# Attention with its queries on partitions, a recurrent branch whose chunks overlap, and the modulation rows of both layers made inside that branch

**Trace summary.** The page is one execution under the profiler, slowest core; times in us unless marked ns, Lnnn a source line. Parts: engine busy times, 40 slices in busy tenths (PEclk is TensorE's granted clock), DMA queues, the critical chain, the costliest instruction groups (busy, mean ns, idle before and its releaser), DMA issues.

```text
span 3986.3 us, 49590 instructions; the slowest of 8 cores (3944.6 to 3986.3 us)
## 1 busy us (share of the span) xinstructions
PE 2815.7 (71%) x17486; PEld 1683.0 (42%) x17486; DVE 1791.6 (45%) x4304; ACT 752.1 (19%) x1267; POOL 537.4 (13%) x658
## 2 busy tenths in 40 slices
PE   3785454758988887888953743637788888888880
PEld 2234111335655555555522311325555555555540
DVE  0229444854433433433563254765433333334465
ACT  2014353501110010111114332321111101110102
POOL 1210222011111111111013011011111111111103
PEclk9678666767898999999986866969989999999995
DMA  9540002579999999999953003559999999999962
GB/s 203 73 90 9 6 0 43 146 140 174 174 174 176 174 173 177 174 174 177 172 85 67 0 0 65 94 126 172 176 173 173 176 174 174 176 175 174 175 115 85
DMA packets 122807, 516.72 MB, mean 130 GB/s; under 512 B 14107, under 2 KB 53449, under 8 KB 73033
## 3 DMA queue, kind: packets, MB, share of 16 engines
q0 software_dynamic: 104944, 461.01, 68.8%
q1 hardware_dynamic: 17625, 52.53, 3.9%
HBM read 936.70 MB, written 21.00 MB: 240 GB/s over the span
## 4 chain that ended last, share of the span: by engine, by line
DMA 43%; PE 29%; DVE 10%; issue 7%; ACT 6%; POOL 3%; DVEq 0%; POOLq 0%; ACTq 0%; SPq 0%
DMA wslot<-moe_w 39%; PE ps L878 5%; PE ps L892 4%; PE ps L827 4%; PE ps L871 4%; PE ps L627 3%; DMA wslot<-mod_w 2%; POOL xres L1438 2%; PE ps L460 1%; PE ps L750 1%; ACT ffn_xn L442 1%; DVE ffn_xn L433 1%; DVE hit L1209 1%; PE ps L641 1%; DVE xc L1098 1%
## 5 line engine op out<-in xcount | busy, mean ns | idle before, releaser
L878 PE MATMUL ps<-xgT,wslot 128*128 128x256 bf16 x4096 | 607.3, 298 | 308.2 <-DMA wslot<-moe_w 308.2
L1288 DVE TENSOR_TENSOR hid<-silu,ps 128x256 bf16<-128x256 f32 x512 | 215.7, 421 | 1049.9 <-ACT silu L1017 1049.9
L878 PEld LDWEIGHTS ps<-xgT,wslot 128*128 128x128 bf16 x4096 | 428.2, 106 | 414.8 <-issue 335.1
L871 PE MATMUL ps<-xgT,wslot 128*128 128x256 bf16 x4096 | 597.4, 295 | 4.5 <-ACT xgT L1009 2.7
L1017 ACT ACTIVATE silu<-ps 128x256 f32<-128x256 f32 x512 | 196.7, 384 | 1873.6 <-PE ps L878 1873.6
L827 PE MATMUL ps<-yg,selT 128*128 128x512 bf16 x2048 | 503.4, 383 | 41.7 <-DVE xres L1252 20.5
L1252 DVE SCALAR_TENSOR_TENSOR xres<-xres,ps 128x512 f32<-128x512 f32 x576 | 390.7, 687 | 275.1 <-PE ps L827 274.4
L892 PE MATMUL ps<-wslot,hid 128*128 128x512 bf16 x2048 | 493.2, 386 | 18.6 <-DVE hid L1288 18.6
L269 POOL DMA_DIRECT2D wslot<-moe_w x384 | 207.2, 540 | 2042.5 <-PE ps L871 1083.3
L871 PEld LDWEIGHTS ps<-xgT,wslot 128*128 128x128 bf16 x4096 | 429.4, 106 | 99.6 <-issue 8.5
L827 PEld LDWEIGHTS ps<-yg,selT 128*128 128x128 bf16 x2048 | 190.4, 98 | 300.1 <-issue 125.6
(11 more groups left out here) (242 smaller groups left out, 2762.1 us busy)
## 6 DMA issues: line engine op xcount, KB each, us to landing
wslot<-moe_w POOLq DMA_DIRECT2D x384, 1024.0 KB, 38.5
wslot<-mod_w POOLq DMA_DIRECT2D x24, 1024.0 KB, 24.7
xst<-x_in SPq DMA_DIRECT2D x4, 2048.0 KB, 12.8
xres<-x_in SPq DMA_DIRECT2D x16, 512.0 KB, 4.0
xm_rows<-xm_tok SPq DMA_DIRECT2D x32, 256.0 KB, 2.9
y<-xres SPq DMA_DIRECT2D x16, 512.0 KB, 2.6
wslot<-w_in POOLq DMA_DIRECT2D x5, 1024.0 KB, 23.1
kv_out<-kvst SPq DMA_DIRECT2D x16, 256.0 KB, 2.0
```

The source lines that it names most:

```text
L871: mm = e.matmul(ps[b][:, 0:256], wslot(p1)[:, dc, fc * 128:(fc + 1) * 128], xgT[e_ % 2][:, dc, :], start=dc == 0, stop=dc == KC - 1)
L878: mm = e.matmul(ps[b][:, 256:512], wslot(p3)[:, dc, fc * 128:(fc + 1) * 128], xgT[e_ % 2][:, dc, :], start=dc == 0, stop=dc == KC - 1)
L1288: e.tensor_tensor(out=hid[fg % 2][:, fc, :], in0=s1[fc % 2], in1=ps[4 + fc % 2][:, 256:512], op=ALU.mult).then_inc(msem['hid'], 1)
```

**Starting point.**

| what | value |
|---|---|
| median of 3 runs | 4010.67 us (3987.53 to 4013.63) |
| the profiled execution | 3987.89 us; its span 3986.3 us, slowest of 8 cores (3944.6 to 3986.3) |
| busy share of the span | PE 71%, DVE 45%, ACT 19%, POOL 13% |
| chain that ended last | DMA 43%, PE 29%, DVE 10%, issue 7%, ACT 6%, POOL 3% |
| of it, expert weights | DMA wslot<-moe_w 39% |
| mean DMA rate | 130 GB/s written |

**Reference program.**

```python
m = silu(c) @ mod_w[l] + mod_b[l]                  # six vectors of 1024: m[0] .. m[5]
h = x * (1 + m[1]) + m[0]
if l == 0:
    q, k, v, xr, xg = split(h @ ab_in_w)           # 4 query heads, 2 kv heads of 128, xr and xg 512 wide
    att = sink_softmax(q k^T * scale) v            # 256 context keys, and own keys within +-128
    xc = centred_conv(xr, 4 taps)                  # recurrent branch, forward and backward
    r, i = sigmoid(block_diag(xc, wa)), sigmoid(block_diag(xc, wx))
    a = exp(-8 * r * softplus(-lam)); u = sqrt(1 - a^2) * i * xc
    hf, hb = scan(h = a*h + u), both directions
    o = concat(att, (hf + hb) * gelu(xg)) @ ab_out_w
else:
    u, v = split(gelu(h @ sgu_in_w + b))
    o = (u * (spatial_w @ layer_norm(v) + spatial_b)) @ sgu_out_w
x = layer_norm(ALPHA * x + m[2] * o)
x = layer_norm(ALPHA * x + m[5] * moe(x * (1 + m[4]) + m[3]))   # 16 experts, each picks its top tokens
```

**Change tried.** Attention: the probabilities become the stationary operand and the values the moving one, with a column of ones as column 129, so that queries lie on partitions and the sum is one column of the result. VectorE divides with one small reciprocal per step, TensorE turns the result back with two transposes, and ScalarE copies it to `attT`.

Recurrent branch: the convolution and projections of chunk c+1 are issued inside chunk c, the four xr banks stay filled so that ScalarE makes the middle tap and bias from PSUM, and GpSimd's arithmetic goes to VectorE and ScalarE.

Modulation: the stages that made rows m[2] to m[4] before the projections and before layer 1's output projection are gone, as is that of layer 1's columns. Their 16 pieces go through slots 4 and 5 during the recurrent branch; a row is made on one partition, has its bias added, is stored to memory and is loaded back to all partitions later. The weights of the projections then have slots of their own from the start, and those of layer 1's output projection are issued ahead of the spatial mixer.

```diff
-        for i in range(2):
+        for i, s in ((0, 4), (1, 0)):
             for h in range(2):
-                piece(f'modc0_{i}_{h}', mod_w[0], i * 1024 + h * 512, 512, 2 * i + h)
-        for i, s in ((2, 0), (3, 2), (4, 0)):
-            for h in range(2):
-                piece(f'modr0_{i}_{h}', mod_w[0], i * 1024 + h * 512, 512, s + h)
+                piece(f'modc0_{i}_{h}', mod_w[0], i * 1024 + h * 512, 512, s + h)
         piece('w_q', w_in, 0, 512, 2)
         piece('w_qsw', w_in, 2048, 512, 3)
         piece('w_kv', w_in, 512, 512, 0)
@@ -229,24 +229,24 @@
         piece('w_xg', w_in, 1536, 512, 3)
         piece('w_out0_0', ab_out_w, 0, 512, 0)
         piece('w_out0_1', ab_out_w, 512, 512, 1)
+        for l, i in MODROWS:
+            for h in range(2):
+                piece(f'modr{l}_{i}_{h}', mod_w[l], i * 1024 + h * 512, 512, 4 + h)
+        for i in range(2):
+            for h in range(2):
+                piece(f'modc1_{i}_{h}', mod_w[1], i * 1024 + h * 512, 512, 4 + h)
         for h in range(2):
             piece(f'modr0_5_{h}', mod_w[0], 5 * 1024 + h * 512, 512, 2 + h)
         moe_pieces(0, (0, 1, 4, 5, 2, 3, 6, 7))
-        for i in range(2):
-            for h in range(2):
-                piece(f'modc1_{i}_{h}', mod_w[1], i * 1024 + h * 512, 512, 2 * i + h)
         for h in range(2):
             piece(f'w_u{h}', sgu_in_w, h * 512, 512, h)
         for h in range(2):
             piece(f'w_v{h}', sgu_in_w, 1024 + h * 512, 512, 2 + h)
-        for i, s in ((2, 0), (3, 2), (4, 0)):
-            for h in range(2):
-                piece(f'modr1_{i}_{h}', mod_w[1], i * 1024 + h * 512, 512, s + h)
-        piece('w_out1_0', sgu_out_w, 0, 512, 2)
-        piece('w_out1_1', sgu_out_w, 512, 512, 3)
+        piece('w_out1_0', sgu_out_w, 0, 512, 0)
+        piece('w_out1_1', sgu_out_w, 512, 512, 1)
         for h in range(2):
-            piece(f'modr1_5_{h}', mod_w[1], 5 * 1024 + h * 512, 512, h)
-        moe_pieces(1, (2, 3, 4, 5, 0, 1, 6, 7))
+            piece(f'modr1_5_{h}', mod_w[1], 5 * 1024 + h * 512, 512, 2 + h)
+        moe_pieces(1, (0, 1, 4, 5, 2, 3, 6, 7))
...
+        def pe_modrow(e, n):
+            l, i = MODROWS[n // 2]
+            p = pieces[f'modr{l}_{i}_{n % 2}']
+            e.wait_ge(*wfull(p))
+            if n > 0:
+                e.wait_ge(mr_add, n)
+            for kc in range(KC):
+                mm = e.matmul(ps[5][0:1, :], sc[:, kc:kc + 1], wslot(p)[:, kc, :], start=kc == 0, stop=kc == KC - 1)
+            mm.then_inc(w_used[p.slot], 1)
+
+        def dve_modrow(e, n):
+            l, i = MODROWS[n // 2]
+            e.wait_ge(mr_ld[n % 2], 16 * (n // 2 + 1))
+            e.wait_ge(*wused(pieces[f'modr{l}_{i}_{n % 2}']))
+            e.tensor_tensor(out=rowb[0:1, n % 2, :], in0=rowb[0:1, n % 2, :], in1=ps[5][0:1, :], op=ALU.add).then_inc(mr_add, 1)
+
+        def sp_modrow(e, n):
+            l, i = MODROWS[n // 2]
+            if n >= 2:
+                e.wait_ge(mr_st[n % 2], 16 * (n // 2))
+            r = RR[f'modb{l}_{i}']
+            e.dma_start(out=rowb[0:1, n % 2, :], in_=rowsrc[r:r + 1, (n % 2) * 512:(n % 2 + 1) * 512]).then_inc(mr_ld[n % 2], 16)
+            if n >= 1:
+                e.wait_ge(mr_add, n)
+                e.dma_start(out=mrow_d[(n - 1) // 2:(n - 1) // 2 + 1, (n - 1) % 2 * 512:((n - 1) % 2 + 1) * 512],
+                            in_=rowb[0:1, (n - 1) % 2, :]).then_inc(mr_st[(n - 1) % 2], 16)
+
+        def sp_modrow_back(e, l, i, key, dst):
+            nrow[key] += 1
+            r = MODROWS.index((l, i))
+            e.dma_start(out=dst, in_=mrow_d[r:r + 1, :].partition_broadcast(P)).then_inc(row_ld[key], 16)
...
-            for i in (2, 3, 4):
-                pe_row(e, 0, i)
...
-                vs = slice(kv * 128, (kv + 1) * 128)
-                vb = [vctx[:, 0, vs], vctx[:, 1, vs], vtok[:, nl, vs], vtok[:, n, vs], vtok[:, nr, vs]]
+                vb = [vctx[:, 0, kv], vctx[:, 1, kv], vtok[:, nl, kv], vtok[:, n, kv], vtok[:, nr, kv]]
                 if itn == 0:
-                    e.wait_ge(ctx_ld[2], 16)
+                    e.wait_ge(ctx_ld[2], 32)
+                    e.wait_ge(v_one, 2)
                 if itn >= 2:
                     e.wait_ge(att_n, itn - 1)
                 e.wait_ge(att_p, 4 * (itn + 1))
-                for kb in range(5):
-                    e.matmul(ps[bo][:, 0:256], vb[kb], pT[itn % 2][:, kb, :], start=kb == 0, stop=kb == 4)
-                for kb in range(5):
-                    mm = e.matmul(ps[bo][:, 256:512], onesb, pT[itn % 2][:, kb, :], start=kb == 0, stop=kb == 4)
+
+                for g in range(2):
+                    for kb in range(5):
+                        mm = e.matmul(ps[bo][:, g * 130:g * 130 + 129], pT[itn % 2][:, kb, g * 128:(g + 1) * 128], vb[kb][:, 0:129],
+                                      start=kb == 0, stop=kb == 4)
                 mm.then_inc(att_o, 1)
+
+            def att_c(itn):
+                b2 = 2 if itn % 2 == 0 else 6
+                e.wait_ge(att_n, itn + 1)
+                e.wait_ge(att_m, 2 * min(itn + 3, NIT))
+                if itn >= 2:
+                    e.wait_ge(att_e, itn - 1)
+                for g in range(2):
+                    mm = e.transpose(psb(b2)[:, 768 + g * 128:768 + (g + 1) * 128], att_q[itn % 2][:, g, :], identb)
+                mm.then_inc(att_t, 1)
 
             att_a(0)
             for itn in range(NIT):
                 if itn + 1 < NIT:
                     att_a(itn + 1)
                 att_b(itn)
+                if itn >= 1:
+                    att_c(itn - 1)
+            att_c(NIT - 1)
...
+
+            banks = (0, 1, 6, 7)
+
+            def lru_x(c, tgs):
+                for tg in tgs:
+                    if c == 1:
+                        e.wait_ge(cv_0, tg + 1)
+                    elif c > 1:
+                        e.wait_ge(xg_ev, 4 * (c - 2) + tg + 1)
                     for kc in range(KC):
-                        mm = e.matmul(ps[tg % 2], wslot(wxr)[:, kc, c * 128:(c + 1) * 128], hT[:, kc, tg * 512:(tg + 1) * 512],
+                        mm = e.matmul(ps[banks[tg]], wslot(wxr)[:, kc, c * 128:(c + 1) * 128], hT[:, kc, tg * 512:(tg + 1) * 512],
                                       start=kc == 0, stop=kc == KC - 1)
                     mm.then_inc(xr_mm, 1)
+
+            def lru_g(c):
+                for tg in range(4):
+                    if c < 3:
+                        e.wait_ge(cv_0, 4 * (c + 1) + tg + 1)
+                    else:
+                        e.wait_ge(xg_ev, 4 * (c - 1) + tg + 1)
+                    for kc in range(KC):
+                        mm = e.matmul(ps[banks[tg]], wslot(wxg)[:, kc, c * 128:(c + 1) * 128], hT[:, kc, tg * 512:(tg + 1) * 512],
+                                      start=kc == 0, stop=kc == KC - 1)
+                    mm.then_inc(xg_mm, 1)
+                    if tg in (1, 2):
+                        lru_mod(5 * c + 1 + tg)
...
+            lru_x(0, range(4))
+            for c in range(4):
                 e.wait_ge(xcb_ok, c + 1)
                 for dr in range(2):
                     for tg in range(4):
                         for g in range(2):
                             i = 16 * c + 8 * dr + 2 * tg + g
...
+                        if c < 3 and tg % 2 == 1:
+                            lru_x(c + 1, (2 * dr + tg // 2,))
+                    lru_mod(5 * c + dr)
+                lru_g(c)
+                lru_mod(5 * c + 4)
...
+            def att_turned(itn):
+                n, kv, b2 = itn // 2, itn % 2, 2 if itn % 2 == 0 else 6
+                e.wait_ge(att_t, itn + 1)
+                e.activation(out=attT[:, 2 * kv:2 * kv + 2, n * 128:(n + 1) * 128],
+                             in_=psb(b2)[:, 768:1024].rearrange("p (a b) -> p a b", b=128), func=AF.Copy).then_inc(att_e, 1)
...
+            def lru_in(c):
+
+                if c == 0:
+                    e.wait_ge(xr_z, 1)
+                else:
+                    e.wait_ge(cv_ok, c)
                 for tg in range(4):
                     e.wait_ge(xr_mm, 4 * c + tg + 1)
-                    if tg == 0:
-                        e.wait_ge(xr_z, c + 1)
-                    e.activation(out=xrp[:, 2 * tg:2 * tg + 2, 2:258], in_=ps[tg % 2].rearrange("p (a b) -> p a b", b=256),
+                    e.activation(out=xrp[:, 2 * tg:2 * tg + 2, 2:258], in_=ps[(0, 1, 6, 7)[tg]].rearrange("p (a b) -> p a b", b=256),
                                  func=AF.Copy).then_inc(xr_ev, 1)
+                if c > 0:
+                    e.wait_ge(r_ix, 2 * c)
+                for tg in range(4):
+                    e.activation(out=xc2[:, tg * 512:(tg + 1) * 512], in_=ps[(0, 1, 6, 7)[tg]], func=AF.Identity,
+                                 bias=vcol('convb', c), scale=vcol('convw', 8 + c)).then_inc(cv_0, 1)
+
+            def lru_xcb(c):
                 e.wait_ge(cv_ok, c + 1)
                 e.activation(out=xcb, in_=xc2, func=AF.Copy).then_inc(xcb_ok, 1)
-                if c > 0:
```

(171 more changed lines are left out.)

64 lines of the change are left out of this document (26 added, 38 removed).

**Forecast.** The prediction took a chain of mostly unchanged expert weights to set the end, with serial stages before it shifting all that follows. Savings of 38 + 52 + 30 + 50 = 170 us from 4011 gave 3840 us, 8 in 10 between 3795 and 3890.

**Outcome.** New time over old: 0.9479, so faster.

The changed kernel takes 3785.4 us (median of 4 runs, 3770.9 to 3828.6) against 3999.1 us (median of 4, 3967.5 to 4013.6): ratio 0.9479, 95% interval 0.9378 to 0.9579.

The account below looks back on a forecast made before the run.

Parts of the forecast that it names:

- The step that failed: Attention: with VectorE relieved, ScalarE and TensorE with hand-overs become the limit, about 87 us in place of 117, 30 saved.
- Layer 0's rows: Before layer 0's projections: waits for modulation pieces and query weights go, some 12 us for rope tables remain; 38 us saved.
- Layer 1's rows: Layer 1, 2459 to 2521 us: waits for row and output-weight pieces go, five broadcasts remain; 52 us saved with the columns.
- The recurrent branch: Recurrent branch, 262 us: VectorE takes most of GpSimd's work, reaching about 155 us; 212 expected in all, 50 saved.
- The way to the other side: Recurrent branch: 16 pieces through two slots, each 24.7 us alone, make it 395 us and the kernel 4024; no chance of its own.
- The experts' clock: Expert stages: granted clock should not change much, since weights limit them; no size given.

Follow-up runs that it names:

- second comparison: The changed kernel run again with no edit, against the kernel before: ratio 0.9534 (0.9463 to 0.9604), median 3791.5 us, lowest 3766.2.

**Why the prediction was right about the direction and wrong about the size.**

**The outcome.** The forecast was 3840 us, the median measured is 3785.4. By the lowest times on one chip 199.6 us are saved (3965.7 to 3766.2), where 170 were forecast, and nearly all of it lies in stages that run one after another ahead of the experts. In two profiles, as means over the cores, they are: the rows' stage gone from layer 0, 44 us (the first score of attention at 221.9 in place of 265.8 us, on the cores at the full clock); attention with the load behind it, 51 us (125.4 to 73.9); the recurrent branch, 49 us (255.9 to 206.9); layer 1's columns, 4 us, and its rows, 48 us (253.5 to 205.7 from the last v matmul to the first matmul of the experts). The sum is 196. The largest is the rows' stages: with them, layer 1's columns and the old weight slots put back the kernel took 3848.8 us at its lowest, so 82.6 of the 199.6 us are theirs, net of what the rows cost the branch.

**Where the 55 us between forecast and measurement lie.** About 12 are the starting point: the forecast took 4011 us for the kernel before, which had a median of 3999.1 in the comparison. About 14 are the medians, which differ by 213.7 us where the lowest times differ by 199.6; in a second comparison they differed by 179.6, so this part goes with the clocks that the executions were granted, and is luck. About 30 are the savings, and most of these 30 are one term.

**The step that failed: what bounds attention afterwards.** The forecast said that ScalarE, at 49 us plus a copy per step, and TensorE, at 68 us, would be the limit "with their hand-overs: about 87 us, 30 saved", for a stage that it read as 117 us long (125 with its first steps and the load behind it). The copy costs 379 ns a step, 12 us in all, so ScalarE's work is 61 us; the forecast put 26 us of hand-overs on top, for which no row spoke. The new attention alone saved 54.0 us (3911.8 against 3965.7), and in it ScalarE was busy 58.9 of the 62.8 us from its first to its last instruction: the hand-overs left 4 us idle, not 26. Scores, probabilities and masks have two buffers each, so ScalarE can work on one step while TensorE and VectorE serve the other. The cause of the old time was VectorE, busy 107.8 of 125.0 us: with the reciprocal and additions alone cut to one column per head, and every matmul left, the kernel took 3915.3 us, 50.4 less than the kernel before on that chip. This term alone is 24 us short (21 in the changed kernel, where the stage ends some 3 us later) and accounts for most of the savings that the forecast missed.

The Trainium skill, in "VectorE: DVE Perf Modes", section "First, the fixed hardware budget", says that the reciprocal is an iterative divide with a repeat count of 8. The trace agrees in kind: 1754 ns on 256 columns, against 425 ns for the multiplication of as many, and 166 ns on 2.

**Layer 0's rows: right, 6 us short.** The forecast took 38 us, 50 of waiting for modulation pieces and query weights less some 12 for the rope tables. The projections started 50 us earlier (51.4 on core 3), and q and k took 7 us more in the mean (90.7 in place of 84.8 on core 3). The tables cost no more than that, as TensorE fills two banks before it needs VectorE; it then waited 5.3 us for the first rotation on core 3. 44 us were left at the first score.

**Layer 1's rows: right.** 52 us were forecast with the columns, 12 to 15 us of them kept back for five rows to land on all partitions; 48 and 4 were measured. The last of the rows landed in 11 to 14 us. Part of the 48 comes from weights that are there early: TensorE makes the first output tiles while the rows land.

**The recurrent branch: right in the sum, 50 forecast and 49 measured, and in part by luck.** The forecast named the wait of the square root for the square behind the next convolution, and had no price in its sum for the modulation rows made inside the branch. Without them a chunk goes from 62 to 40.6 us and the branch from 256 to 191, 65 us. The rows give 16 back: with their hand-over between TensorE, VectorE and memory left out a chunk took 42 to 43 us, with it 46 to 47. A branch that gained more than forecast and a cost that was left out met near 50.

**The way to the other side did not open.** The forecast's rival had each of the 16 pieces in the branch take 24.7 us alone. With at most two in flight they landed in 8 to 14 us there (core 7; 10.5 is the median of all mod_w pieces).

**The experts' clock: right in its sense, not free.** The forecast said that it should matter little. Layer 0's experts took 1220.2 and 1219.4 us on a core with 0.94 and 0.93. In the changed kernel's first profile core 7 had 0.79 there against 0.90 and took 1233 us for 1222; layer 1's experts took 1237.7 us at 0.87 and 1218.0 at 0.93. So a lower clock costs 11 to 20 us in each layer. It also came in single executions of the kernel before.

**What to carry to other kernels.**

- When the busy engine of a pipelined stage is relieved, take the next engine's busy sum as the forecast, and add hand-overs only if the rows show them; count the buffers first. Here, with two buffers, 4 us of them showed in a stage of 63.
- Small preparatory work that has a stage of its own near a weight load can be put inside a long stage with a quiet DMA queue and an idle engine. It cost 15 us there and saved 97, with new weight slots. A second bank and another place in each engine's order might win back part of the 9 us of its hand-over; no run tried it.
- A value that is the same along the free axis is best computed where it is one column: the layout decides how long a reciprocal is.

**What the runs showed of the hardware.**

The granted clock in dense projections is not the same for all cores of a die. In the second profile of the changed kernel, windows of cores 1 and 3, both on die 0:

```profile
140.00:200.00 60.00, 59.31 (x227) 24.19 (x226) 19.44 (x29) 0.00 (x0) 19.64 (x17) 0.81 0.24 36
```

```profile
140.00:200.00 60.00, 59.31 (x275) 26.58 (x274) 20.37 (x34) 7.02 (x12) 16.90 (x14) 1.00 0.36 84
```

At 0.81 core 1 took 110 us from its first to its last q and k matmul, core 3 at 1.00 (2.4 GHz) 91 us. Cores 0 and 1 were low together, 2 and 3 full. The Trainium skill, in "TensorE: Matmul & The Clock Gate", section "Seeing it yourself", tells of a peak-current limiter that takes a whole die to 13/16 of the full clock. The level agrees with 0.81; that it takes a whole die does not, here it took a pair of cores, and the measurement decides. Attention feels it little: from first to last score it took 60.5 to 60.9 us on the four cores at the lower level and 58.0 to 58.5 us on the other four. ScalarE is its busiest engine at both (60.7 us on core 1, 59.0 on core 3; TensorE 54.3 and 49.2).
